# Six warm-up products instead of three ahead of a projection on eight cores

**Profile.** How to read it: one execution, slowest core, us unless ns; L and a number is a source line. 1 busy time by engine, 2 the same in 40 slices (tenths; PEclk the granted TensorE clock), 3 DMA queues, 4 the chain that set the end, 5 groups by cost and what they waited for, 6 DMA issues and landing times.

```text
span 207.9 us, 3109 instructions; the slowest of 8 cores (202.7 to 207.9 us)
## 1 busy us (share of the span) xinstructions
PE 192.7 (93%) x1061; PEld 161.5 (78%) x1061; DVE 152.5 (73%) x268; ACT 132.4 (64%) x250; POOL 66.3 (32%) x94
## 2 busy tenths in 40 slices
PE   7299999999999969999499999999999899999993
PEld 3278888878897859887378887789998899878792
DVE  4477886721886999997899938689879696497942
ACT  2475756521749989899933056489988797563920
POOL 0000000034703220000000699966697997420000
PEclk9759999999999999999979999999999999999999
DMA  4999999995699997525101520058983802579011
GB/s 82 294 303 313 320 299 345 260 278 147 190 301 308 313 292 231 157 83 165 52 0 51 182 71 5 0 97 205 276 243 69 220 19 86 125 184 330 36 50 50
DMA packets 22671, 36.54 MB, mean 176 GB/s; under 512 B 2352, under 2 KB 9264, under 8 KB 22656
## 3 DMA queue, kind: packets, MB, share of 16 engines
q1 hardware_dynamic: 21360, 32.15, 53.7%
q10 hardware_dynamic: 1296, 4.20, 5.7%
HBM read 35.78 MB, written 0.57 MB: 175 GB/s over the span
## 4 chain that ended last, share of the span: by engine, by line
PE 66%; DVE 13%; ACT 9%; DMA 7%; issue 3%; ACTq 1%; SPq 0%
PE ps L1202 13%; PE ps L1204 12%; PE ps L1203 12%; PE ps L1372 7%; PE ps L1357 6%; PE ps L1264 5%; DVE w_low L907 4%; DMA w_loaded<-w_in_d 3%; PE ps L1331 3%; DMA w_loaded<-w_pgate_d 3%; PE ps L1332 3%; ACT w_high L699 2%; PE ps L1211 1%; PE ps L1210 1%; DVE KTB L1011 1%
## 5 line engine op out<-in xcount | busy, mean ns | idle before, releaser
L1202 PE MATMUL ps<-w_high,hT 128*128 128x512 f32 (+1 forms) x166 | 60.1, 362 | 0.3 <-DVE VB L1033 0.3
L1204 PE MATMUL ps<-w_low,hT 128*128 128x512 f32 (+1 forms) x166 | 59.0, 356 | 0.0
L1203 PE MATMUL ps<-w_high,hT 128*128 128x512 f32 (+1 forms) x166 | 58.8, 354 | 0.0
L907 DVE TENSOR_TENSOR w_low<-w_loaded,w_high 128x512 fp32r<-128x512 f32 x57 | 37.8, 703 | 13.4 <-ACT w_high L699 13.3
L699 ACT ACTIVATE w_high<-w_loaded 128x512 fp32r<-128x512 f32 x57 | 33.5, 624 | 16.7 <-PE ps L1204 5.9
L1202 PEld LDWEIGHTS ps<-w_high,hT 128*128 128x128 f32 x166 | 31.7, 191 | 5.6 <-issue 1.0
L1204 PEld LDWEIGHTS ps<-w_low,hT 128*128 128x128 f32 x166 | 31.5, 190 | 4.8
L1203 PEld LDWEIGHTS ps<-w_high,hT 128*128 128x128 f32 x166 | 31.7, 191 | 4.4
L631 POOL CAST w_high<-w_loaded 128x512 fp32r<-128x512 f32 (+1 forms) x17 | 10.3, 607 | 64.1 <-PE ps L1204 60.0
L1120 DVE TENSOR_TENSOR PT<-ps,PT 128x512 fp32r<-128x512 f32 (+1 forms) x32 | 18.4, 618 | 4.5 <-ACT PT L847 4.5
L943 DVE SCALAR_TENSOR_TENSOR hT<-hT_loaded,small,hT 128x64 fp32r<-128x64 f32 (+2 forms) x17 | 12.8, 751 | 10.4 <-ACT hT L731 5.9
(11 more groups left out here) (199 smaller groups left out, 381.2 us busy)
## 6 DMA issues: line engine op xcount, KB each, us to landing
w_loaded<-w_in_d SPq DMA_DIRECT2D x48, 256.0 KB, 8.9
x_rows<-x_rows_d ACTq DMA_DIRECT2D x8, 512.0 KB, 7.1
hT_loaded<-xT_d SPq DMA_DIRECT2D x7, 512.0 KB, 13.7
w_loaded<-w_out_d SPq DMA_DIRECT2D x13, 256.0 KB, 3.4
w_loaded<-w_pgate_d SPq DMA_DIRECT2D x13, 256.0 KB, 4.5
U<-strip_scratch SPq DMA_DIRECT2D x8, 216.0 KB, 5.2
w_loaded<-w_in_d SPq DMA_DIRECT2D x8, 128.0 KB, 9.4
U<-strip_scratch SPq DMA_DIRECT2D x8, 128.0 KB, 6.2
```

The source lines that it names most:

```text
L907: dv.tensor_tensor(low(s), loaded(s), high(s).bitcast(F32), ALU.subtract).then_inc(w_lo_dve, 1)
L1202: pe.matmul(dst, lhs[0], rhs[0], start=first, stop=False, skip_group_check=skip)
L1203: pe.matmul(dst, lhs[1], rhs[0], start=False, stop=False, skip_group_check=skip)
L1204: return pe.matmul(dst, lhs[0], rhs[1], start=False, stop=last, skip_group_check=skip)
```

**Timings so far.**

| | value |
|---|---|
| median time | 209.04 us |
| profiled execution: time | 209.66 us |
| profiled execution: span of the slowest core (core 1) | 207.9 us |
| TensorE matmul busy, core 1 | 192.7 us (93%) |
| VectorE, ScalarE, GpSimd busy, core 1 | 152.5, 132.4, 66.3 us |

**Reference program.**

```python
h = rms_norm(x, ln_g)
proj = h @ w_in                      # split into qa, ka, va, ga, qb, kb, vb, gb
ya = mixture_of_dilations(norm(qa) * scale, norm(ka), va, rel_bias)
yb = gqa_dense_blocks(rope(norm(qb)) * scale, rope(norm(kb)), vb)
y = concat([ya * silu(ga), yb * silu(gb)])
x = x + y @ w_out
x = x + (p @ w_ple) * sigmoid(x @ w_pgate)
```

**Change tried.** The warm-up loop runs six times in place of three. Nothing else differs.

```diff
-WARM_UP, WARM_COLS = 3, 416
+WARM_UP, WARM_COLS = 6, 416
```

**After the run.** Faster: a run takes 0.65% less time than it did.

With six warm-up products the kernel takes 208.15 us (median of 14 executions) against 208.97 us before (14 executions); the ratio of the comparable executions is 0.9935, 95% interval 0.9911 to 0.9959, that is 1.4 us or 0.65% less. Eight of the 14 executions after the change are comparable, with 206.66 to 208.39 us and a median of 207.4 us.

What follows compares the result with a forecast made beforehand. TensorE was taken to set the pace where the change acts. The slowest span was to fall 0.95 us, from core 1's 207.9 to core 4's 206.95 us (206.8 + 0.15); forecast 208.1 us, range 207.1 to 209.4.

Steps and rivals of the forecast that it cites:

- The cause: First weight slice: the late start costs core 1 2.63 us of half clock; with six products core 1 gains 1.7 us.
- The idle stretch: TensorE ahead of the first slice: core 1 idles 3.69 us, then half clock; without long idling, full clock everywhere.
- The time: Whole kernel: 208.1 us, range 207.1 to 209.4; chance 0.42 of faster by over 0.5%, 0.47 of within 0.5%.
- The shifts reach the end: After the wait before 17.28 us TensorE is busy without a gap, so shifts in the cores' starts reach the end.
- The price of the added products: Warm-up: three more products take 4.16 us, six end near 9.9 us, second slice starts at 14.0 us on all cores.
- The early cores: Early cores start 3.4 us later; the wait before 17.28 absorbs about 1.2 us; core 0 ends near 205.2 us.
- The forecast saving: Slowest core's span: core 4 at 206.95 us in place of core 1 at 207.9, 0.95 us less.
- The way to a slower time: Cores like core 4 delayed up to 1.6 us, clock falling in the first slice anyway: 210.4 us; chance of slower 0.11.

**Why the prediction was right, and in which steps it was wrong.**

**The cause, as predicted.** The prediction said that the slowest core lost 2.6 us by running its first weight slice at half clock after an idle stretch, and that warm-up work up to the slice's landing would give it back. That is the main cause of the measured 0.65% (ratio 0.9935): core 1 took 6.67 us for slice 0 before and takes 4.04 us with six products, and its span fell from 207.9 to 205.1 us. (Slice 0 is the first weight slice, slice 1 the second; the late cores are 1, 3, 4 and 7, whose first slice landed last, and the early cores the other four.) Holding the first slice back to 7.67 us or later on all cores with three products, so that TensorE sat idle instead of working, gave 0.9996 of the time before. So it is the work ahead of the slice, not the later start of the early cores. With no warm-up at all the ratio was 0.9997: three products, ended 2 to 4 us ahead of the late cores' slice, had been worth nothing in the kernel's time. The same three products begun at 3.76 us instead of 1.46 us, so that they ended about when the slice landed, gave a median of 204.5 us for the slowest core of a die (nine dies), against 206.2 us before (56 dies) and 205.3 us with six (21 dies). So it is the time of the work that counts, and not its amount alone.

**The idle stretch: right as a tendency, not as a rule.** The prediction took the idle time ahead of the slice as the reason of the half clock. With the first slice held, three cores of one execution had the same warm-up of three products (4.53 us) and the same idle time of 1.7 us, and took 4.06, 5.56 and 6.84 us for slice 0. With six products core 1 still idled 1.41 us and kept the full clock. What decides between them is open.

**The time: partly luck.** The forecast of 208.1 us meets the plain median of 208.15 us only by luck. The comparable executions have a median of 207.4 us, and the saving is 1.4 us where 0.95 us was forecast. The next steps say why.

**The shifts reach the end: right for the late cores, on core 4 in part by luck.** Core 1 gained 2.83 us at the start of slice 1 and 2.8 us at the end, core 7 1.88 and 1.9. Core 4 gained 1.63 and 1.5, but TensorE was not busy without a gap there, as the prediction had it. Only 0.98 us of the gain was left at the first transposes (75.38 us before, 74.40 after), behind a new wait of 0.45 us for VectorE at the third slice, and a shorter wait near the end gave the rest back (timeline of core 4, TensorE, before and after):

```profile
191.67 0.50 PE L1202 MATMUL ps<-late_vb,xnT 128*128 128x512 f32 x1 [1.14 <-DVE xnT L1180]
190.24 0.50 PE L1202 MATMUL ps<-late_vb,xnT 128*128 128x512 f32 x1 [0.50 <-DVE xnT L1180]
```

**The price of the added products: the step that failed.** It took three more products to cost as much as the first three, 4.16 us, so that the warm-up would end near 9.9 us and slice 1 start at 14.0 us everywhere. A warm-up product runs in two passes, and the first passes stand 0.69 us apart, twice the 0.35 us of the later ones: half clock, although the profile's rows give a granted clock of 1.00 for that stretch. Once the clock rises a product takes 0.70 us in place of 1.39. The whole warm-up of six took 5.99 to 7.52 us against 3.85 to 4.53 for three: core by core the three more cost 2.1 to 3.0 us. First products came at 7.06 to 8.85 us, slice 1 at 11.35 to 12.89 us, 1.1 us or more before the forecast. Core 4 therefore gained 1.63 us where a loss of 0.15 us was forecast, and the slowest span became 205.3 us, not 206.95.

The Trainium skill ("TensorE: Matmul & The Clock Gate", section "What's actually happening") states that the throttled clock is the default and activity releases it; the passes 0.69 us apart at the start agree. It also says that the gate's window is free-running and doesn't restart with the kernel, so that the moment of the rise varies; by that rule the cost of a warm-up product differs from core to core, and the trace agrees (4.4 to 4.8 us on core 1, 7.2 to 7.8 us on core 7). It puts the variation at 0.5 us either way; the spread of about 3 us between cores measured here decides.

**The early cores: the delay was absorbed, and something else made core 0 late.** It was said that a wait ahead of the third slice would absorb 1.2 us of the early cores' delay and that core 0 would end 2.2 us later. It does end 2.3 us later, but that is luck. Its first slice started only 1.09 us later and slice 1 1.32 us, where 3.4 us was forecast, and the wait swallowed 1.2 us of it, the size that was forecast: the product of the third slice that started at 17.28 us before starts at 17.38 us, and the one that waits for VectorE near 99 us moved by 0.10 us, from 98.94 to 99.04. Timeline of core 0 (TensorE), before the change:

```profile
98.94 0.63 PE L1313 MATMUL ps<-ident,raw 128*128 128x128 f32 x4 [2.95 <-DVE KTA L1011]
...
135.63 1.19 PE L1372 MATMUL ps<-PT,VB 128*128 128x256 f32 x8
```

And after it:

```profile
17.38 0.47 PE L1202 MATMUL ps<-w_high,hT 128*128 128x512 f32 x1
...
99.04 1.09 PE L1313 MATMUL ps<-ident,raw 128*128 128x128 f32 x4 [2.95 <-DVE KTA L1011]
...
137.65 1.19 PE L1372 MATMUL ps<-PT,VB 128*128 128x256 f32 x8
```

The last of these starts 2.02 us later than before and the one near 99 us 0.10 us later, so 1.9 us of the 2.3 arise between 99 and 138 us. In that stretch core 0 now loses clock, which it did not before (busy time by stretch, core 0 after the change):

```profile
98.00:100.00 2.00, 0.96 (x5) 0.99 (x6) 1.92 (x5) 1.95 (x5) 0.00 (x0) 0.51 0.10 36
100.00:102.00 2.00, 2.00 (x6) 1.58 (x6) 1.85 (x4) 1.94 (x4) 0.00 (x0) 0.50 0.00 0
102.00:104.00 2.00, 2.00 (x6) 1.55 (x5) 1.96 (x3) 0.39 (x1) 0.00 (x0) 0.50 0.00 0
```

Six of the eight cores had such a fall before the change and six after it, so the change didn't bring it in; it struck core 0 in place of core 3. The prediction had no term for it. On core 0 it made one of the two slowest spans, 205.3 us; core 4 ends at 205.3 us as well, so this loss alone didn't set the time. The other early cores (2, 5 and 6) started slice 1 0.6 to 1.6 us later and ended 0.4 to 1.0 us later.

The forecast saving was 0.95 us and the timed one 1.4 us: with the added products at 2.1 to 3.0 us and not 4.16 us, three of the four late cores were not delayed by the warm-up at all, and core 7 by 0.52 us at most.

**The way to a slower time** (210.4 us) needed the late cores to be delayed by the warm-up with the clock falling all the same. Only core 7 began its slice later (0.52 us), cores 1, 3 and 4 still waited 0.43 to 1.41 us for theirs, and all four took 4.03 to 4.05 us for it. The figure itself has no working: core 4's 206.8 us, the delay of up to 1.65 us and the 1.76 us between span and time would give 210.2 us.

**What to carry to other kernels.**

When cores of a chip receive their first data at different times, size a warm-up by the latest core and check it in that core's rows: warm-up work that ends 2 to 4 us early was worth nothing here (0.9997 without any), and keeping the engine at work until about the landing was worth 0.65%. Three products begun later did at least about as well as six (204.5 us over nine dies and 205.3 us over 21 for the slowest core of a die, 206.2 us before), so a later start of the same work is worth a try too. Price added warm-up products by the spacing of their passes, not by the length of the first ones, since those behind the rise of the clock cost half. Overrunning a little is cheap: eight products measured the same as six (0.9943 and 0.9935).

**What the runs showed of the hardware.**

- The granted clock reads 1.00 for the first 8 us on every core, while passes 0.69 us apart show half of the speed. On core 7 before the change it reads 1.00 from 8 to 12 us although ten products took 4.60 us:

```profile
8.00:10.00 2.00, 1.73 (x4) 1.48 (x5) 1.96 (x4) 1.51 (x3) 0.00 (x0) 1.00 1.00 322
10.00:12.00 2.00, 2.00 (x6) 1.51 (x6) 1.50 (x3) 1.63 (x3) 0.00 (x0) 1.00 0.98 289
```

  The second row has 6 products (x6) in 2 us of busy time. Core 1 had just as many in the same 2 us before the change, at a granted clock of 0.50, and 11 after it, at 1.00. Where the count and the clock disagree, the count is right. The Trainium skill ("TensorE: Matmul & The Clock Gate", section "Seeing it yourself") warns that these clock events can be unreliable; this row agrees.
- The clock's rise, as the spacing of the passes shows it, came between 4.4 and 7.8 us on eight cores of one execution that all began at 1.45 to 1.46 us. The same warm-up of three products (4.53 us) and the same idle time of 1.7 us were followed by ten products in 2.60 us on one core and in 4.64 us on another of the same execution.
- A wait of TensorE of 3 us near 100 us is followed by half clock on some cores and not on others. It cost 0.7 us a core with eight products, where on core 1 the 4 us from 100 us ran at a mean granted clock of 0.66, and 1.9 us on core 0 with six, where the fall lasted from 98 to about 105 us.
